# The first two weight slots of an encoder taken together, chunk by chunk

**Profiler page.** One profiled execution on the slowest core, in us unless ns is written; L12 is line 12 of the kernel. 1 busy time (PEld: TensorE's weight loads), 2 busy tenths in 40 slices (PEclk: granted clock), 3 DMA queues, 4 the chain that ended last, 5 costly groups with the idle time before them and its releaser, 6 DMA issues.

```text
span 874.7 us, 8988 instructions; the slowest of 8 cores (871.0 to 874.7 us)
## 1 busy us (share of the span) xinstructions
PE 841.5 (96%) x3608; PEld 669.1 (76%) x3608; DVE 449.6 (51%) x594; ACT 356.3 (41%) x449; POOL 88.9 (10%) x104
## 2 busy tenths in 40 slices
PE   4999999999999999999999999999998999899996
PEld 3688877777787888888888888888886888678875
DVE  4582226576454333333443333344458954788885
ACT  4522235543534322222112222233246435777765
POOL 3100011110621111110000111111100010100001
PEclk9999999999999999999999999999999999999999
DMA  8322220101622222222232222222062413999992
GB/s 249 125 97 96 97 97 1 47 1 28 214 97 97 96 97 97 97 96 73 97 103 90 97 97 97 96 97 73 25 201 100 155 61 120 294 340 341 342 335 91
DMA packets 16889, 110.44 MB, mean 126 GB/s; under 512 B 2000, under 2 KB 2000, under 8 KB 4560
## 3 DMA queue, kind: packets, MB, share of 16 engines
q1 hardware_dynamic: 16848, 109.87, 36.2%
HBM read 109.34 MB, written 0.52 MB: 126 GB/s over the span
## 4 chain that ended last, share of the span: by engine, by line
PE 86%; DMA 4%; DVE 4%; ACT 2%; issue 2%; POOL 2%; SPq 0%; ACTq 0%; DVEq 0%
PE bank L316 85%; DMA raw<-in_w 3%; DVE w_lo L1071 1%; POOL hA_lo L1558 1%; DMA xT<-in_x 1%; ACT w_hi L702 1%; PE bank L447 0%; DVE ht L1084 0%; POOL own_lo L1558 0%; DVE sq_sum L1078 0%; DVE hs L1216 0%; ACT hA_hi L740 0%; DVE den L1208 0%; PE bank L564 0%; DVE den L1205 0%
## 5 line engine op out<-in xcount | busy, mean ns | idle before, releaser
L1071 DVE TENSOR_TENSOR w_lo<-raw,w_hi 128x2048 fp32r<-128x2048 f32 (+1 forms) x99 | 225.0, 2275 | 200.5 <-ACT w_hi L702 199.9
L702 ACT CAST w_hi<-raw 128x2048 fp32r<-128x2048 f32 (+1 forms) x100 | 187.2, 1873 | 138.6 <-PE bank L316 124.6
L316 PE MATMUL bank<-hB_hi,w_hi 128*128 128x512 f32 x392 | 155.3, 396 | 0.0
L316 PE MATMUL bank<-hB_lo,w_hi 128*128 128x512 f32 x392 | 154.6, 394 | 0.0
L316 PE MATMUL bank<-hB_hi,w_lo 128*128 128x512 f32 x384 | 151.5, 395 | 0.0
L316 PE MATMUL bank<-hA_hi,w_hi 128*128 128x512 f32 x200 | 82.9, 415 | 15.9 <-DVE hA_lo L1116 10.7
L316 PEld LDWEIGHTS bank<-hB_hi,w_hi 128*128 128x128 f32 x392 | 73.9, 188 | 17.5 <-issue 0.2
L316 PEld LDWEIGHTS bank<-hB_lo,w_hi 128*128 128x128 f32 x392 | 73.9, 188 | 17.3 <-issue 0.2
L316 PEld LDWEIGHTS bank<-hB_hi,w_lo 128*128 128x128 f32 x384 | 72.3, 188 | 16.8
L872 ACT ACTIVATE silu<-silu 128x512 f32<-128x512 f32 x22 | 13.9, 633 | 170.4 <-DVE silu L1290 170.4
L316 PE MATMUL bank<-hA_lo,w_hi 128*128 128x512 f32 x200 | 80.4, 402 | 0.0
(11 more groups left out here) (209 smaller groups left out, 1138.3 us busy)
## 6 DMA issues: line engine op xcount, KB each, us to landing
raw<-in_w SPq DMA_DIRECT2D x96, 1024.0 KB, 6.2
xT<-in_x SPq DMA_DIRECT2D x8, 512.0 KB, 9.5
raw<-in_w SPq DMA_DIRECT2D x3, 512.0 KB, 4.4
raw<-in_w_gate SPq DMA_DIRECT2D x2, 512.0 KB, 6.9
raw<-in_w SPq DMA_DIRECT2D x2, 256.0 KB, 7.7
w_a<-in_a SPq DMA_DIRECT2D x1, 512.0 KB, 4.6
g_final<-in_final SPq DMA_DIRECT2D x1, 512.0 KB, 12.7
out_y<-y_tok SPq DMA_DIRECT2D x2, 256.0 KB, 2.2
```

Of the source, the lines that this page charges most:

```text
L316: return nc.tensor.matmul(out, lhsT, rhs, start=start, stop=stop)
L702: S.copy(w_hi[at][:, 0:w], raw[i][:, 0:w]).then_inc(w_hi_ready, 1)
L1071: V.tensor_tensor(w_lo[at][:, 0:w], raw[i][:, 0:w], w_hi[at][:, 0:w].bitcast(F32), ALU.subtract).then_inc(w_lo_ready, 1)
```

**Old kernel.**

| what | before |
|---|---|
| median of 3 runs | 876.98 us (876.79 to 877.08) |
| profiled execution | 876.43 us |
| its span, slowest core (core 1) | 874.7 us (cores 871.0 to 874.7) |
| PE busy | 841.5 us (96%) |
| PEld, DVE, ACT, POOL busy | 669.1, 449.6, 356.3, 88.9 us |
| granted TensorE clock, core 1, mean | 0.995 of full |
| chain that ended last | PE 86%, DMA 4%, DVE 4%, ACT 2%, issue 2%, POOL 2% |
| PE busy in 0 to 10, 10 to 15, 15 to 20, 20 to 25, 25 to 30 us | 0.00, 4.30, 3.91, 3.27, 4.59 us |
| granted clock in 25 to 30 us | 0.66 |
| transfers in 0 to 5, 5 to 10, 10 to 15, 15 to 20 us | 98, 140, 358, 375 GB/s |

**Task.**

```python
h = _rmsnorm(x, norm_mix_g[0])
proj = h @ w_in
q, k, v, o, gt = jnp.split(proj, ...)
gt = (gt + b_gate)...            # input and forget gates, 16 columns
h_f = _mlstm_scan(q, k, v, ig_f, jax.nn.log_sigmoid(fg_f))
...
```

**Patch.** The weight stream's slots 1 and 2 change places, so slots 0 and 1 are both q and the gate is slot 2. Both first slots are loaded, rounded and split in five pieces (one, one, two, two and two chunks of x), each beside its chunks of x. TensorE takes both slots chunk by chunk into four banks, twelve matmuls a chunk; then the norm sum, the gate slot and slots 3 and 4. Ahead of all that it runs 24 matmuls of constants into a bank that the gate overwrites. The adds of squares move behind the pieces, and the second `take_qk` ahead of the gates.

```diff
-S_QK, S_GATE0, S_V, S_O, S_OUT = (0, 2, 3, 4), 1, 5, 9, 13
+S_QK, S_GATE0, S_V, S_O, S_OUT = (0, 1, 3, 4), 2, 5, 9, 13
...
-FIRST = [slice(0, SLOT // 4), slice(SLOT // 4, SLOT // 2), slice(SLOT // 2, SLOT)]
+FIRST = ((0, 1), (1, 2), (2, 4), (4, 6), (6, 8))
+FIRST_OF = [next(i for i, (a, b) in enumerate(FIRST) if a <= k < b) for k in range(KC)]
+WARM = 24
...
+            for i, (a, b) in enumerate(FIRST):
+                for slot in range(2):
+                    cs = slice(256 * a, 256 * b)
+                    done = first_raw[slot][i] if i + 1 < len(FIRST) else raw_loaded[slot]
+                    sp.dma_start(raw[slot][:, cs], w_in[slot][:, cs]).then_inc(done, 16)
+                    if slot == 0:
+                        sp.dma_start(xT[:, a:b, :], x_in[:, a:b, :]).then_inc(x_loaded[i], 16)
+            load_slot(2)
...
+            def first_two():
+                for k in range(KC):
+                    for slot in range(2):
+                        pe.wait_ge(*((first_lo[slot], FIRST_OF[k] + 1) if k < FIRST[-1][0] else (w_lo_ready, slot + 1)))
+                        if slot == 0:
+                            pe.wait_ge(h_lo_ready, k + 1)
+                        hi, lo = w_parts(slot, KC, 2 * P)
+                        for r in range(2):
+                            cs = slice(r * P, (r + 1) * P)
+                            last = three(bank[2 * slot + r][:, :], (hi[:, k, cs], lo[:, k, cs]),
+                                         (h_of[0][0][:, k, :], h_of[0][1][:, k, :]), k == 0, k == KC - 1)
+                        if k == KC - 1:
+                            last.then_inc(slot_done, 1)
+
             pe.wait_ge(const_made, 3)
-            for i in range(4):
-                if i >= 2:
-                    pe.wait_ge(qk_taken, 2 * i - 2)
-                by_feature(S_QK[i], [2 * i % 4, (2 * i + 1) % 4], h_of[0], 0 if i == 0 else None)
-                if i == 0:
-                    norm_sum(0, 7, 5)
-                    by_feature(S_GATE0, [6], h_of[0])
+            for _ in range(WARM):
+                mm(bank[6][:, 0:P], ones[:, :], ident[:, :], True, True)
+            first_two()
+            norm_sum(0, 7, 5)
+            by_feature(S_GATE0, [6], h_of[0])
+            for i in range(2, 4):
+                pe.wait_ge(qk_taken, 2 * i - 2)
+                by_feature(S_QK[i], [2 * i % 4, (2 * i + 1) % 4], h_of[0])
...
+            for i, (a, b) in enumerate(FIRST):
+                first_high(0, i)
+                for c in range(a, b):
+                    high(0, c)
+                first_high(1, i)
+                for c in ((), (), (0, 1, 2), (3, 4), (5, 6, 7))[i]:
+                    square(0, c)
             split(2)
+            split(3)
             norm_rstd(0, 7, 5)
...
+            for i, (a, b) in enumerate(FIRST):
+                dve.wait_ge(x_loaded[i], 16)
+                scaled_by_gain(0, a)
+                first_low(0, i)
+                if i == 0:
                     first_norm_low()
+                if b > a + 1:
+                    scaled_by_gain(0, a + 1)
+                first_low(1, i)
+                for c in ((), (), (), (1, 2), (3, 4, 5, 6, 7))[i]:
+                    add_square(0, c)
...
             split(2)
+            split(3)
             dve.wait_ge(rstd_done, 1)
             take_qk(0)
+            take_qk(1)
             dve.wait_ge(pad_loaded, 16)
...
-            split(3)
+            split(4)
             dve.wait_ge(gate_act, 3)
...
-            take_qk(1)
-            split(4)
             take_qk(2)
```

More of the change, by code:

```diff
@@ L209, in gain @@
             return consts[:, c0 + c:c0 + c + 1]
-        x_loaded = [sem(f"x_loaded{i}") for i in range(4)]
+        x_loaded = [sem(f"x_loaded{i}") for i in range(len(FIRST))]
         x_back = [sem(f"x_back{i}") for i in range(4)]
@@ L223, in build @@
         col_step, gate_parts = sem("col_step"), sem("gate_parts")
-        first_raw, first_hi, first_lo = [sem(f"first_raw{i}") for i in range(2)], sem("first_hi"), sem("first_lo")
+        first_raw = [[sem(f"first_raw{s}_{i}") for i in range(len(FIRST) - 1)] for s in range(2)]
+        first_hi, first_lo = [sem(f"first_hi{s}") for s in range(2)], [sem(f"first_lo{s}") for s in range(2)]
         v_tile, v1_tile, half_o = sem("v_tile"), sem("v1_tile"), sem("half_o")
@@ L277, in _ @@
             sp.dma_start(consts[:, :], consts_in).then_inc(consts_loaded, 16)
[L278 to L288, removed]
+            for i, (a, b) in enumerate(FIRST):
[6 more added lines that the diff above has]
+            load_slot(2)
             sp.dma_start(pad[:, :], pad_in).then_inc(pad_loaded, 16)
-            for n in range(2, S_OUT + 2):
+            for n in range(3, S_OUT + 2):
                 load_slot(n)
@@ L328, in by_feature @@
             def by_feature(n, outs, h, h_from=None, ready=h_lo_ready, middle=None):
-                if n:
-                    pe.wait_ge(w_lo_ready, n + 1)
+                pe.wait_ge(w_lo_ready, n + 1)
                 hi, lo = w_parts(n, KC, P * len(outs))
                 for k in range(KC):
-                    if n == 0 and k in (0, 2, 4):
-                        pe.wait_ge(*((first_lo, k // 2 + 1) if k < 4 else (w_lo_ready, 1)))
                     if h_from is not None:
@@ L710, in square @@
                 if e == 0:
-                    act.wait_ge(x_loaded[c // 2], 16)
+                    act.wait_ge(x_loaded[FIRST_OF[c]], 16)
                 else:
@@ L744, in _, with first_high @@
             log_exp_table()
[L745 to L761, removed]
+            def first_high(slot, i):
+                last = i + 1 == len(FIRST)
+                act.wait_ge(raw_loaded[slot] if last else first_raw[slot][i], 16)
+                cs = slice(256 * FIRST[i][0], 256 * FIRST[i][1])
+                S.copy(w_hi[slot][:, cs], raw[slot][:, cs]).then_inc(w_hi_ready if last else first_hi[slot], 1)
+            for i, (a, b) in enumerate(FIRST):
[5 more added lines that the diff above has]
+                    square(0, c)
             split(2)
+            split(3)
             norm_rstd(0, 7, 5)
@@ L769, in _ @@
             S.activation(g_soft[64:100, :], g_soft[64:100, :], ACT.Ln, bias=ones[64:100, 0:1]).then_inc(gate_act, 1)
[L770 to L774, removed]
+            split(S_QK[3])
+            act.wait_ge(gate_dve, 8)
+            S.activation(g_cols[64:100, :], g_log[0:36, :], ACT.Exp, scale=-1.0).then_inc(gate_act, 1)
             split(S_V)
@@ L1106, in _, with first_low @@
             dve.wait_ge(consts_loaded, 16)
[L1107 to L1113, removed]
+            def first_low(slot, i):
+                last = i + 1 == len(FIRST)
+                dve.wait_ge(*((w_hi_ready, slot + 1) if last else (first_hi[slot], i + 1)))
+                cs = slice(256 * FIRST[i][0], 256 * FIRST[i][1])
+                V.tensor_tensor(w_lo[slot][:, cs], raw[slot][:, cs], w_hi[slot][:, cs].bitcast(F32), ALU.subtract
+                                ).then_inc(w_lo_ready if last else first_lo[slot], 1)
             def first_norm_low():
@@ L1117, in first_norm_low @@
                                 ).then_inc(h_lo_ready, 1)
[L1119 to L1122, removed]
-                    first_norm_low()
[L1124 to L1131, removed]
+            for i, (a, b) in enumerate(FIRST):
[3 more added lines that the diff above has]
+                if i == 0:
+                    first_norm_low()
+                if b > a + 1:
[3 more added lines that the diff above has]
+                    add_square(0, c)
             def take_qk(i):
```

**Effect.** The kernel now needs 0.56% less time.

The changed kernel takes 871.56 us (median; 876.61 us before), a ratio of 0.9944 with a 95% interval of 0.9932 to 0.9956: 4.9 us less by the ratio, 5.05 us between the medians. A few executions show one die at a lower clock and a time many per cent longer; ratios and means here leave them out.

What follows compares the result with a forecast made beforehand. The prediction took TensorE to bound almost the whole span, starved before 27.50 us. The two slots' matmuls would end at 33.5 instead of 40.9 us, a gain of 7.4 us: 877.0 - 7.4 = 869.6 us, range 867.0 to 873.0 us.

Steps and rivals of the forecast that it cites:

- a pair of chunks covers 5.5 us: At the start, ScalarE's and VectorE's extra splits were to fit, as a pair of chunks covers 5.5 us of TensorE.
- The sum for the two slots' 96 matmuls: Start after the change: first matmul at 9.5 us, 22.1 us of matmuls, some 2 us of waiting, end at about 33.5 us.
- The matmuls of constants: Ahead of slot 0, while TensorE was idle anyway: they should have the clock up when chunk 0 is ready.
- The step that was mis-sized: Kernel before, at 27.50 us: 54 of 96 matmuls left, 13.4 us, ending at 40.9 us without the gate in between.
- The step that failed: Late waits for weights (13.93 and 14.92 us) begin when TensorE frees buffers, so they were to move along with the gain.
- The rival in which waits hold the lower clock for all 96 matmuls: At the start, 96 x 0.43 us would end at 50.8 us, 9.9 us later, giving 886.9 us; slower had chance 0.03.
- The gate's chain, with two slots instead of three to hide behind: Behind the first two slots: the gate's chain should just fit behind two slots; no size given.

**Why the prediction was right in direction, and too large.**

The prediction was 869.6 us, 7.4 us less than before, within 867.0 to 873.0 us. The time fell as it said and lies within that range, but by 4.9 us.

**The main cause is TensorE's order: two slots taken together, twelve matmuls a chunk of x.** With that order alone put back (slot 0 first, then slot 1; loads, queues and matmuls of constants as changed) the kernel took 879.86 us, 0.45% more than before, against 871.56 us. Before, six matmuls of 0.23 us ended sooner than the next chunk could be scaled, rounded and split, and TensorE waited between 18 and 28 us (1.22, 1.80 and 0.20 us ahead of three chunks on core 1), the last time at 0.43 us a matmul; now a pair of chunks covers 5.5 us, and after 9.87 us it waits 1.15 us in all on core 5 (excess over 0.23 us of the gaps at 12.7, 15.8, 17.5 and 29.0 us: 0.24 + 0.18 + 0.23 + 0.50).

**The sum for the two slots' 96 matmuls** put their end at 33.5 us; it came at 33.8 us (core 5). That it fits so well is partly luck, as its terms erred against each other: the first matmul came at 9.87 instead of 9.5 us, the waits were 1.15 instead of 2 us, and the matmuls took 0.7 us more than 96 x 0.23 us, mostly as the second start after each wait comes 0.1 us later. The longest wait, inside chunk 6 and ahead of slot 1's six matmuls, is for VectorE's low part of slot 1 at 28.07 us: 1.37 us while GpSimd works, 0.69 us elsewhere. The Trainium skill ("SBUF — State Buffer", section "🔬 SBUF: two separate sides") has a VectorE operation with two SBUF inputs and a GpSimd operation that reads SBUF share a port pair that one of them holds for a whole instruction; these two durations agree.

**The matmuls of constants** were expected to have the clock up in time. They did: the first real matmuls come 0.23 us apart. But that is worth nothing that these runs can measure. Without them the ratio to before was 0.9936 (0.9912 to 0.996), with them 0.9944; added alone to the kernel before they gave 1.0012. They hold TensorE until 9.87 us, 1.9 us after chunk 0 was ready at 7.98 us, and so spend about what the higher clock returns (2.4 us, for twelve matmuls 0.23 instead of 0.43 us apart); and chunk 1 was not ready before 12.8 us. The Trainium skill ("TensorE: Matmul & The Clock Gate", section "What's actually happening") calls the throttled clock the default that activity releases; the rows agree, at 0.43 us apart from 9.88 to 13.43 us without the constants and 0.23 us behind.

**The step that was mis-sized** is the side of before: "at 27.50 us 54 of the 96 matmuls of the two slots are left", which put the two slots' end at 40.9 us. That is core 1, the latest of eight: its transposes of the gate's columns, right behind the stretch that the change reorders, came at 70.90 us, the mean of the cores at 69.77 us. Core 1 itself did gain 7.4 us there (70.90 to 63.51), as forecast, but the mean gained 6.3 us (69.77 to 63.46). So 1.1 of the 7.4 us was the choice of core, and the slowest core after is another one (core 5).

**The step that failed** is that late waits for weights "move along". The two that it named, of 13.93 and 14.92 us in the last stage, cost little: with all transfers of that stage halved both kernels became only 2 to 3 us shorter in the mean span of the cores, and their distance did not grow (4.6 us). Another one did not move along: ScalarE's wait for slot 64, the first weights of the second layer's output projection, rose from 0.98 to 2.05 us in the mean of the cores, and the lead of the changed kernel fell from 6.7 us at 662 us (the end of a long run of matmuls) to 5.3 us at 764 us (the norm ahead of the last stage). With that slot and the next one cut to half a load in both kernels, the lead held (6.0 and 5.9 us) and they ended 5.9 us apart. All ten traces go the same way: the stretch between these two places takes 101.1 to 101.7 us where the wait is at most 1.14 us, and 103.0 to 103.6 us where it is 2.05 us or more, also in the slower kernel with TensorE's order put back. So 7.4 - 1.1 - 1.4 = 4.9 us, the measured gain; 0.4 us gained between 63 and 662 us and 0.3 us lost behind 764 us about cancel.

**What stays open** is why slot 64 lands later. Its load starts when the buffer comes free, so its start moved with the lead; in the slowest core (core 5) it took 7.25 us. In the eight traces with that slot whole, the wait goes with how close in step the cores are: where the times of ScalarE's split of slot 61, shortly before, have a standard deviation of 0.5 to 0.9 us over the cores, the wait is 2.1 to 2.4 us (the changed kernel and its variants with the constants, the slower one with TensorE's order put back among them); where it is 1.1 to 1.8 us, it is 0.8 to 1.1 us. Cores that ask for the same bytes at once might explain it, but that was not tried by itself. The Trainium skill ("HBM Reference", section "Specifications (TRN2)") has two cores share the bandwidth of one stack; no run here separates the pairs.

The rival in which waits hold the lower clock for all 96 matmuls (886.9 us) did not come about: apart from the short waits the matmuls come 0.23 us apart from the first one to the last, and the granted clock is 1.00 in each 5 us from 0 to 30 us (0.66 before in 25 to 30 us). The gate's chain, with two slots instead of three to hide behind, did fit: TensorE runs from 29.49 to 63.59 us without a break.

**What to carry to other kernels.**

When an engine outruns operands that arrive in pieces, give each piece more of the work that is coming anyway; it filled the waits here, and did what warming the clock did not. Price the gain on the mean of all cores at a landmark behind the change, not on the slowest core, and follow the lead through later landmarks: transfers that start earlier need not land earlier by as much. A long transfer in the chain of waits need not be a cost: here TensorE was busy for 20.00 of 20 us beside such transfers. Halving them in both kernels shows what they are worth.

**What the runs showed of the hardware.**

The column of the granted clock did not show the slow start: it has 1.00 for 10 to 15 us both before and without the matmuls of constants, where matmuls start 0.43 us apart; their distance is the surer sign. A rate once raised was lost after some waits and kept after others. In the kernel before with the constants added, matmuls at 0.23 us were followed by a wait of 2.37 us and, 1 us later, by matmuls at 0.43 us. In the changed kernel with TensorE's order put back, a wait of the same 2.37 us (core 7, up to 19.39 us) left the twelve matmuls behind it 0.23 us apart. So the length of one wait does not tell it; waits up to 0.5 us in the changed kernel left the rate as it was.
